# Sparse attention: mask, minimum and move to SBUF in one VectorE operation, with later steps each taken one slot later

### Which function is being tuned?

```python
def masked_softmax(s, mask):
    s = jnp.where(mask, s, -jnp.inf)
    m = jnp.max(s, axis=-1, keepdims=True)
    m = jnp.where(jnp.isfinite(m), m, 0.0)
    e = jnp.where(mask, jnp.exp(s - m), 0.0)
    d = jnp.sum(e, axis=-1, keepdims=True)
    return e / jnp.where(d > 0, d, 1.0)
...
    sc = jnp.einsum('bqgrd,bcgd->bgrqc', qb, kc) * scale
    pc = masked_softmax(sc, cmp_end[None, :] <= tpos[:, None])
    o_cmp = jnp.einsum('bgrqc,bcgd->bqgrd', pc, vc)
    # the same with the selected keys (ps, o_slc) and the window (pw, o_win)
    o = gb[..., 0:1] * o_cmp + gb[..., 1:2] * o_slc + gb[..., 2:3] * o_win
```

### What does the change do?

The matmuls that add the mask are taken out. One VectorE operation reads the scores from the bank, adds the mask from SBUF, writes the sums to SBUF and leaves the minimum of each row, with 1e20 as the start of the minimum. ScalarE's exponential then works in place in SBUF, and the bank is free for the next scores after VectorE's operation and no longer after the exponential. VectorE scales slot g - 1 in slot g, after the operation above. TensorE transposes slot g - 2 where it was g - 3, and multiplies slot g - 3 with the values as before. VectorE's `ada_rows` goes from the start of an even slot to its end, and TensorE's share of the query projection is put ahead of the transposes and starts one slot later.

```diff
@@ -614,9 +614,8 @@
         cos, sin = tab[:, 0:T], tab[:, T:2 * T]
         cos_c, sin_c, perm = tab[:, 2 * T:2 * T + N_CMP], tab[:, 2 * T + 32:2 * T + 32 + N_CMP], tab[:, 2 * T + 64:]
-        far = sb(st, "nsa_far", [P, P], F32R)
-        cfar = sb(st, "cmp_far", [P, TT, 32], F32R)
-        ident_r = sb(st, "nsa_ident", [P, P], F32R)
+        near = sb(st, "nsa_near", [P, T])
+        cfar = sb(st, "cmp_far", [P, TT, 32])
         gates = sb(st, "gates", [P, TT, 24])
         kc = sb(st, "kc", [P, 32])
         vc = sb(st, "vc", [32, P])
@@ -847,11 +846,11 @@
             for g in range(slots + 3):
                 m, b, p, i, w = place(g)
                 if g == 0:
-                    te.wait_ge(*pool.at("masks"))
                     te.wait_ge(*dve.at("roped", "k_win"))
                     te.wait_ge(*dve.at("vc"))
                     te.wait_ge(*act.at("natural", 1))
-                if g % 12 == 0 and p < 3:
+                    te.wait_ge(*pool.at("masks"))
+                if g % 12 == 1 and p < 3:
                     query = h_unit(UQ[p + 1])
                 for hh in range(2):
                     rows = head_rows(hh)
@@ -859,31 +858,30 @@
                         if m % TT == 0 and b == 0:
                             te.wait_ge(*dve.at("roped", p))
                         if g:
-                            te.wait_ge(*act.at("nsa exp", hh, g - 1))
+                            te.wait_ge(*dve.at("nsa least", hh, g - 1))
                         key = (kc, keys[0], keys[1])[b]
-                        te.matmul(s_bank[hh][:, 0:w], q[p % 2][rows, i * P:(i + 1) * P], key[rows, 0:w], start=True, stop=False)
-                for hh in range(2):
-                    if g < slots:
-                        part, mask = (s_bank[hh][:, 0:32], cfar[:, i, :]) if b == 0 else (s_bank[hh][:, i * P:(i + 1) * P], far[:, :])
-                        te.matmul(part, ident_r[:, :], mask, start=False, stop=True).then_inc(*pe.next("nsa scores", hh, g))
-                for hh in range(2):
-                    if g >= 3:
-                        m2, b2, p2, i2, w2 = place(g - 3)
-                        te.wait_ge(*dve.at("nsa probs", hh, g - 3))
+                        te.matmul(s_bank[hh][:, 0:w], q[p % 2][rows, i * P:(i + 1) * P], key[rows, 0:w], start=True, stop=True).then_inc(*pe.next("nsa scores", hh, g))
+                if g < slots and p < 3 and g % 12:
+                    run(query, 1)
+                if 2 <= g < slots + 2:
+                    m2, b2, p2, i2, w2 = place(g - 2)
+                    for hh in range(2):
+                        te.wait_ge(*dve.at("nsa probs", hh, g - 2))
+                        if g >= 3:
+                            te.wait_ge(*act.at("nsa moved", hh, g - 3))
                         for j in range(0, w2, P):
                             n = min(P, w2 - j)
                             t = te.transpose(t_bank[hh][0:n, j:j + P], Pm[hh][m2 % 2][b2][:, j:j + n], ident[:, :])
-                        t.then_inc(*pe.next("nsa turned", hh, g - 3))
+                        t.then_inc(*pe.next("nsa turned", hh, g - 2))
                 if 0 < g <= slots and g % 2 == 0:
                     ada_turn(g // 2 - 1)
+                if g < slots and p < 3 and g % 12 == 10:
+                    te.wait_ge(*dve.at("raw", p + 1))
+                    rope_tensor(p + 1, raw[:, :], lin[UQ[p + 1] % 2][:, :])
                 for n in range(2) if g == 1 else (g,) if 1 < g < slots else ():
                     ada_tensor(n)
-                if g < slots and p < 3:
-                    run(query, 1)
-                    if g % 12 == 10:
-                        te.wait_ge(*dve.at("raw", p + 1))
-                        rope_tensor(p + 1, raw[:, :], lin[UQ[p + 1] % 2][:, :])
                 if g >= 3:
+                    m2, b2, p2, i2, w2 = place(g - 3)
                     for hh in range(2):
                         te.wait_ge(*act.at("nsa moved", hh, g - 3))
                     if b2 == 0 and i2 == 0 and p2 >= 2:
@@ -903,22 +901,20 @@
             after(sc, "nsa projections")
             for g in range(slots + 3):
                 m, b, p, i, w = place(g)
-                if g >= 3:
-                    m2, b2, p2, i2, w2 = place(g - 3)
+                if 2 <= g < slots + 2:
+                    m2, b2, p2, i2, w2 = place(g - 2)
                     for hh in range(2):
                         n = min(P, w2)
-                        sc.wait_ge(*pe.at("nsa turned", hh, g - 3))
-                        if g >= 6:
-                            sc.wait_ge(*pe.at("nsa sums", hh, g - 6))
+                        sc.wait_ge(*pe.at("nsa turned", hh, g - 2))
+                        if g >= 5:
+                            sc.wait_ge(*pe.at("nsa sums", hh, g - 5))
                         sc.activation(PT[hh][b2][0:n, 0:(w2 + P - 1) // P, :], t_bank[hh][0:n, 0:max(w2, P)].rearrange("p (j q) -> p j q", q=P),
-                                      ACT.Copy).then_inc(*act.next("nsa moved", hh, g - 3))
+                                      ACT.Copy).then_inc(*act.next("nsa moved", hh, g - 2))
                 if g < slots:
                     for hh in range(2):
                         k = 4 * b
-                        sc.wait_ge(*dve.at("nsa max", hh, g))
-                        if g >= 6:
-                            sc.wait_ge(*pe.at("nsa turned", hh, g - 6))
-                        sc.activation(Pm[hh][m % 2][b][:, 0:w], s_bank[hh][:, 0:w], ACT.Exp, bias=small[hh][:, k + 1:k + 2], scale=-1.0,
+                        sc.wait_ge(*dve.at("nsa least", hh, g))
+                        sc.activation(Pm[hh][m % 2][b][:, 0:w], Pm[hh][m % 2][b][:, 0:w], ACT.Exp, bias=small[hh][:, k + 1:k + 2], scale=-1.0,
                                       accum_out=small[hh][:, k + 2:k + 3]).then_inc(*act.next("nsa exp", hh, g))
                     if p < 3 and g % 12 == 1:
                         split_hi(UQ[p + 1] + 1)
@@ -931,29 +927,31 @@
             ve.wait_ge(*pool.at("masks"))
             for g in range(slots + 3):
                 m, b, p, i, w = place(g)
-                if 0 < g <= slots and g % 2 == 0:
-                    ada_rows(g // 2 - 1)
                 if g < slots:
                     for hh in range(2):
-                        S, sm, k = s_bank[hh], small[hh], 4 * b
+                        sm, k = small[hh], 4 * b
                         ve.wait_ge(*pe.at("nsa scores", hh, g))
-                        least = ve.tensor_reduce(sm[:, k + 1:k + 2], S[:, 0:w], AX.X, ALU.min)
-                        if b == 0 and i == 0:
-                            least.then_inc(*dve.next())
-                            ve.wait_ge(*dve.here())
-                            least = ve.tensor_scalar(sm[:, k + 1:k + 2], sm[:, k + 1:k + 2], 1e20, None, ALU.min)
-                        least.then_inc(*dve.next("nsa max", hh, g))
+                        if g >= 6:
+                            ve.wait_ge(*pe.at("nsa turned", hh, g - 6))
+                        far = cfar[:, i, :] if b == 0 else near[:, T - w:T]
+                        ve.tensor_tensor_reduce(Pm[hh][m % 2][b][:, 0:w], s_bank[hh][:, 0:w], far, 1.0, 1e20,
+                                                ALU.add, ALU.min, sm[:, k + 1:k + 2]).then_inc(*dve.next("nsa least", hh, g))
+                if 1 <= g <= slots:
+                    m1, b1, p1, i1, w1 = place(g - 1)
                     for hh in range(2):
-                        sm, k = small[hh], 4 * b
-                        ve.wait_ge(*act.at("nsa exp", hh, g))
-                        c = 3 * p + 12 * hh + b
-                        if b == 0 and i == 0:
+                        sm, k = small[hh], 4 * b1
+                        ve.wait_ge(*act.at("nsa exp", hh, g - 1))
+                        c = 3 * p1 + 12 * hh + b1
+                        if b1 == 0 and i1 == 0:
                             ve.tensor_scalar(sm[:, k + 2:k + 3], sm[:, k + 2:k + 3], 1e-30, None, ALU.max).then_inc(*dve.next())
                             ve.wait_ge(*dve.here())
                         ve.reciprocal(sm[:, k + 3:k + 4], sm[:, k + 2:k + 3]).then_inc(*dve.next())
                         ve.wait_ge(*dve.here())
-                        Pg = Pm[hh][m % 2][b][:, 0:w]
-                        ve.tensor_scalar(Pg, Pg, sm[:, k + 3:k + 4], gates[:, i, c:c + 1], ALU.mult, ALU.mult).then_inc(*dve.next("nsa probs", hh, g))
+                        Pg = Pm[hh][m1 % 2][b1][:, 0:w1]
+                        ve.tensor_scalar(Pg, Pg, sm[:, k + 3:k + 4], gates[:, i1, c:c + 1], ALU.mult, ALU.mult).then_inc(*dve.next("nsa probs", hh, g - 1))
+                if 0 < g <= slots and g % 2 == 0:
+                    ada_rows(g // 2 - 1)
+                if g < slots:
                     if p < 3 and g % 12 == 2:
                         split_lo(UQ[p + 1] + 1)
                     if p < 3 and g % 12 == 9:
@@ -979,10 +977,9 @@
             gp.wait_ge(*tab_in.at("in"))
```

(5 more changed lines are left out.)

### Where does the old version spend its time?

The page is one execution under the profiler, slowest core; times in us unless marked ns, Lnnn a source line. Parts: engine busy times, 40 slices in busy tenths (PEclk is TensorE's granted clock), DMA queues, the critical chain, the costliest instruction groups (busy, mean ns, idle before and its releaser), DMA issues. The chain is left out here.

```text
span 3339.4 us, 44713 instructions
## 1 busy us (share of the span) xinstructions
PE 3138.4 (94%) x17144; PEld 2680.9 (80%) x17144; DVE 2163.1 (65%) x4042; ACT 1283.1 (38%) x2260; POOL 810.0 (24%) x706
## 2 busy tenths in 40 slices
PE   7999899999999999997998989888989999999998
PEld 5556578888776788885776868888989999999998
DVE  4465546465556563645444348997878888888886
ACT  3244643233334332333442233337843433333333
POOL 1000210000000200014000013578824343433431
PEclk9699999999999999997999989999999999999999
DMA  3342112223211232221121222454599989999893
GB/s 139 126 164 79 38 63 95 101 89 103 68 57 51 82 97 99 95 98 46 45 67 63 95 76 83 131 188 171 225 331 313 330 310 320 325 324 339 309 324 120
DMA packets 182690, 516.03 MB, mean 155 GB/s; under 512 B 15056, under 2 KB 77520, under 8 KB 177360
## 3 DMA queue, kind: packets, MB, share of 16 engines
q1 hardware_dynamic: 129344, 307.27, 27.1%
q0 software_dynamic: 40464, 160.45, 13.9%
q10 hardware_dynamic: 12672, 45.47, 3.6%
HBM read 476.42 MB, written 36.70 MB: 154 GB/s over the span
## 5 line engine op out<-in xcount | busy, mean ns | idle before, releaser
L238 PE MATMUL bank<-h_hi,w_hi 128*128 128x512 f32 (+1 forms) x2528 | 963.6, 381 | 68.9 <-ACT w_hi L206 15.1
L238 PE MATMUL bank<-h_lo,w_hi 128*128 128x512 f32 (+1 forms) x2528 | 950.0, 376 | 0.0
L212 DVE TENSOR_TENSOR w_lo<-w_raw,w_hi 128x1024 fp32r<-128x1024 f32 (+1 forms) x460 | 589.3, 1281 | 319.9 <-ACT w_hi L206 315.1
L206 ACT ACTIVATE w_hi<-w_raw 128x1024 fp32r<-128x1024 f32 (+1 forms) x508 | 546.2, 1075 | 530.6 <-PE bank L238 512.3
L238 PEld LDWEIGHTS bank<-h_hi,w_hi 128*128 128x128 f32 x2528 | 484.5, 192 | 154.9 <-issue 49.9
L238 PE MATMUL bank<-h_hi,w_lo 128*128 128x512 f32 (+1 forms) x2528 | 598.3, 374 | 9.5 <-POOL w_lo L219 9.5
L238 PEld LDWEIGHTS bank<-h_lo,w_hi 128*128 128x128 f32 x2528 | 485.4, 192 | 65.6 <-issue 10.3
L238 PEld LDWEIGHTS bank<-h_hi,w_lo 128*128 128x128 f32 x2528 | 461.1, 190 | 76.6 <-POOL w_lo L219 10.5
L238 PE MATMUL bank<-e_hi,w_hi 128*128 128x384 f32 x1024 | 345.3, 337 | 9.2 <-DVE e_lo L2368 9.2
L238 PE MATMUL bank<-e_lo,w_hi 128*128 128x384 f32 x1024 | 344.2, 336 | 0.0
L2277 POOL DMA_INDIRECT own_row<-in_u_rows,own_e x128 | 156.9, 1226 | 301.0 <-DVE sums L2405 261.1
(11 more groups left out here) (432 smaller groups left out, 4336.8 us busy)
## 6 DMA issues: line engine op xcount, KB each, us to landing
w_raw<-in_w SPq DMA_DIRECT2D x476, 512.0 KB
ada_w<-in_ada_w POOLq DMA_DIRECT2D x24, 1024.0 KB, 5.1
expert_weights<-G ACTq DMA_DIRECT2D x12, 2048.0 KB, 7.2
Gin<-expert_weights SPq DMA_DIRECT2D x32, 768.0 KB
w_raw<-in_w SPq DMA_DIRECT2D x32, 704.0 KB
hidden_ahead<-u_stage ACTq DMA_DIRECT2D x48, 192.0 KB
ahead<-hidden_ahead SPq DMA_DIRECT2D x24, 384.0 KB
x<-in_x ACTq DMA_DIRECT2D x4, 512.0 KB, 10.7
```

What stands on the lines that cost most here:

```text
L206: sc.activation(w_hi[s][:, 0:n], w_raw[raw_slot[u]][:, 0:n], ACT.Copy).then_inc(*w_hi_made.next(u))
L212: ve.tensor_tensor(w_lo[s][:, 0:n], w_raw[raw_slot[u]][:, 0:n], w_hi[s][:, 0:n], ALU.subtract).then_inc(*w_lo_made.next(u))
L238: m = te.matmul(out, wt, moving, start=(not low and k == 0 and moving is hi), stop=(low and k == len(blocks) - 1))
```

### What were the times without the change?

| what | value |
|---|---|
| time, median of three runs | 3338.28 us |
| the profiled execution's own time | 3340.91 us |
| its span | 3339.4 us |
| TensorE busy | 3138.4 us (94%) |
| VectorE busy | 2163.1 us (65%) |
| ScalarE busy | 1283.1 us (38%) |
| the 48 slots | about 91 to 284 us |
| granted TensorE clock, 91 to 130 us | 0.53 and 0.50 |
| the same, 130 to 170 us | 0.92 and 0.74 |
| the same, 170 to 284 us | 1.00 |

### Faster or slower?

The kernel now needs 0.76% more time.

The changed kernel takes 3364.93 us (median, 3362.66 to 3369.86), the kernel before 3337.28 us in the same comparison. The ratio is 1.0076, 95% interval [1.0054, 1.0099]: slower by some 18 to 33 us.

What follows compares the result with a forecast made beforehand. TensorE's own list of work was taken to set the pace in the slots, busy 184.81 of 193.00 us. About 24 us saved against 33 us of new stall gave +9 us: 3347 us, range 3322 to 3366.

Steps and rivals of the forecast that it cites:

- The wait for the copy: TensorE's turn of the modulation rows waits for VectorE's later copy: 1.4 us of new stall in 24 slots, 33 us.
- The clock: In the 48 sparse attention slots, the new stall of 33 us was taken as a little less where the clock is low.
- The gains: TensorE's savings in the 48 slots, from mask matmuls taken out and shorter waits: together about 24 us.
- the mask matmuls: Two per slot hold TensorE for 0.25 us at full clock; about 14 us saved with the slots at half clock.
- waits inside the slots: TensorE's waits shrink as the bank comes free earlier and probabilities lie ready a slot earlier: 8.2 us open, 10 taken.
- The net: Over the whole kernel, about 24 us saved against 33 us of new stall: +9 us, 3347 us, no measurable change.
- The given way to end clearly slower: Full 1.8 us stall in every even slot and first slots longer at low clock: about 3365 us; slower, chance 0.32.

### Why was the prediction right about the wait and wrong about the net?

**The cause.** The copy of the modulation rows was moved to the end of VectorE's even slots, where it stands behind two operations on this slot's scores and two scalings, and TensorE's next instruction in order needs it. TensorE's loads of weights waited for it 32.5 us in 24 slots, and its clock fell behind nine of these waits. With the copy alone put back to the start of the slot the kernel took 3301.7 us in place of 3364.9, faster than the 3339.7 us of the kernel before beside it. So the late copy costs about 63 us, and all else in the change gains about 38.

Each entry of the table is a kernel that ran. The kernel before is the third line with the copy early, and the changed kernel is the second line with the copy late. The new order is the scaling and the transposes on their new slots; "early" is the start of an even slot of VectorE, "late" its end, in the old order behind the scalings of the same slot.

| length of the slots, us (granted clock) | copy early | copy late |
|---|---|---|
| mask by matmul and reduction, the new order | 173.8 (0.96) | 251.3 (0.74) |
| the one operation, the new order | 154.6 (0.97) | 217.1 (0.81) |
| mask by matmul and reduction, the old order | 196.2 (0.87) | 309.9 (0.67) |

**The wait for the copy: right.** The prediction gave it 1.4 us in each of 24 slots, 33 us, from the durations of the operations ahead of the copy. It measured 32.5 us on the loads of TensorE's weights. As idle time of the matmuls it was 25.9 us, since the last matmuls still ran when the loads began to wait.

**The clock: the step that failed.** The prediction took the wait as the whole price of the late copy, and counted it "a little less where the clock is low". The late copy cost 62.5 us of the slots, of which only 26.0 were idle time. The other 36.5 us were the same matmuls running slower, since the granted clock over the slots was 0.81 and not 0.97. TensorE's two levels are 1.2 and 2.4 GHz, and it fell to the lower one nine times, each time within 2.4 us of the end of a wait for the copy, none of which was longer than 2.6 us; with the copy first it stayed at 1.00 from 99 us to the end of the slots. That the idle time does this, and not the late copy in some other way, is shown by the kernel that kept the late copy and filled the waits with matmuls whose results nothing reads: its clock was 0.98, and it took 3348.6 us against 3364.9 with about 52 us more work. Three kernels with the same 1350 TensorE instructions (the copy early; the copy late but TensorE's turn moved behind the products with the values; the changed kernel) give the steps between: waits for the copy of 0.2, 17.8 and 32.5 us, clocks of 0.97, 0.89 and 0.81, and slots of 154.6, 186.1 and 217.1 us, the middle one from the fastest of its ten runs. The waits for the copy are not all that sets the clock: with the old mask and reduction put back in the changed kernel they were 32.1 us and the clock was 0.74.

The Trainium skill, on the page "Perfetto Trace Analysis", section Matmul Optimizations, says that "the matmul engine dynamically scales power based on utilization, so it's important that matmuls execute back-to-back in batches"; the three kernels above, with clocks of 0.97, 0.89 and 0.81, agree. The Trainium skill's page "TensorE: Matmul & The Clock Gate", section "A second HAM failure mode: psum-queue depth-cycling", tells of a kernel whose clock swings since TensorE is idle for short times between groups of matmuls; the changed kernel, whose clock falls nine times between 101 and 306 us, is such a case.

**The gains: too small.** The prediction gave 14 us to the mask matmuls and 10 us to waits inside the slots. With the copy early, putting the mask matmuls and the reduction back cost 19.2 us of the slots, 18.8 of them busy time at nearly the same clock (0.97 to 0.96), so here the work itself was sized too small. The new order, alone against the kernel before, was worth 22.4 us of the slots (196.2 to 173.8), and 18.7 us by the medians of the whole time; 4.7 of the 22.4 is idle time and 17.8 busy time, at a clock that rose from 0.87 to 0.96. Most of that lies in the first slots: the kernel before was at the lower level from 92 to 133 us, the new order only from 88 to 98 us. The 8 to 10 us of waits were an upper bound for the idle part only.

**The net.** The terms were -24 and +33, for +9 us and no measurable change at 3347 us. In the slots they measured -41.6 and +62.5, for +20.9. The medians moved by 27.7 us; the rest of the span moved between the profiled runs of these kernels by some microseconds either way (3051.5 to 3064.1 us behind the slots), and no cause of that was looked for. Of the 17.6 us by which the gains were too small, 12.4 come with the order and 5.2 with the operation and the mask matmuls. The error was mostly one thing on both sides: the sum had no term for a clock that the change itself lowers or raises. The measured 3364.9 us still lies inside the stated 3322 to 3366 us, but at its very end, and by luck: the range reached so far for another reason. The given way to end clearly slower, a wait of the full 1.8 us in each even slot and first slots that keep their low clock longer, had the size, 3365 us. Neither came about: the mean wait was 1.35 us, the first slots had a better clock than before (0.83 in 89 to 120 us, where the kernel before had 0.55), and the last ones lost it.

**Left open.** Why the kernel before had a clock of 0.50 to 0.53 from 91 to 130 us, with TensorE busy for 35.8 of the 39.0 us. In every kernel here the clock first falls at 88 to 92 us, ahead of any wait for the copy and at most 2 us behind a wait of TensorE of 1.6 us for the first rotated queries; what decides how long it then stays low (to 98 us with the copy early in the new order, to 133 us before) was not found. Nor was it tried how much of the 19.2 us of the new operation comes from the bank that is free earlier, and not from the matmuls taken out.

### What carries over to other kernels?

When work is moved within an in-order list, follow what stands behind it on the other engines: a copy of 0.42 us, put behind four other operations of a VectorE slot, held up TensorE for 1.4 us each time, and putting two lines back turned 0.8% slower into 1.3% faster. Where TensorE is nearly always busy, price a new wait by more than its length: here 26 us of idle time took 36.5 us more from the matmuls around it, so read the granted clock and the mean of one matmul beside the idle time. Waits that are short but come back regularly are easy to overlook, and here they were the costly ones.

### What did the runs show of the hardware?

- Waits of at most 2.6 us, one in each pair of slots, were enough to bring the granted clock from 0.97 over 155 us to 0.81 over 217 us for the same 1350 instructions. The clock fell behind nine of the 24 waits and not behind the others, two of which found it low already. With waits of up to 3.4 us in the old order it was 0.67 over 310 us.
- Work that nothing needs, in place of idling, made the changed kernel faster: its slots took 206.5 us for 1590 TensorE instructions against 217.1 us for 1350.
- VectorE's one operation that adds, writes to SBUF and keeps the minimum takes 688 ns for 512 columns out of the bank, where the reduction alone took 683; reading its result out takes 83 ns more, and the next operation starts while it runs. ScalarE's exponential of 512 columns takes 714 ns from SBUF and took 694 from the bank.
